# The products of p and w_ple in halves along the routing chain, and the first gather taken by feature halves

## What was changed

The products of p and w_ple each sum over two halves of p's features (k = 0 and 1). The first product now has its second half after the second router product, and the fourth has its first half after the sums of the places and its second half behind the first gather. The first gather signals each half of its features, and VectorE takes each half as it is signalled. TensorE waits for three copies, not four, ahead of the plan, starts chunk 0 on the first half of xgT, and waits for the second half and the fourth copy behind chunk 0. VectorE waits for the fourth product before it writes the unit table, which lies over w_ple. ScalarE's program is as it was.

```diff
@@ -526,7 +526,8 @@
     s_init = signal("first_scatter_zeroed")
     s_sums0 = signal("moe_sums_zeroed")
     s_sel0 = signal("first_selection_ready")
-    s_ga0 = signal("first_gathered")
+    s_ga0 = signal("first_gathered_halves", 2)
+    s_xg0 = signal("first_half_taken")
     s_sel = signal("selection_ready")
     s_selw = signal("weighted_selection_ready")
     s_ga = signal("gathered")
@@ -1222,13 +1223,14 @@
             pe.wait_ge(s_x.sem, s_x.at(L, 1))
             transpose_tile(1, x_block, 0)
             wo_product(1, 1, 3, range(KT)).then_inc(s_static_used.sem, 1)
-            def ple_product(i, bank):
+            def ple_product(i, bank, ks=range(2)):
 
                 t, f = divmod(i, 2)
-                for k in range(2):
+                for k in ks:
                     last = mm(ps[:, bank, :], pinT[:, k, t * P:(t + 1) * P], w_ple[:, k, f * 512:(f + 1) * 512],
                               start=(k == 0), stop=(k == 1))
-                last.then_inc(s_pw_p.sem, 1)
+                    if k == 1:
+                        last.then_inc(s_pw_p.sem, 1)
 
             need(J_ROUTER)
             pe.wait_ge(s_hT.sem, s_hT.at(L, 6))
@@ -1237,13 +1239,13 @@
             transpose_tile(1, x_block, 1)
             pe.wait_ge(s_wple.sem, 16 * (L + 1))
             pe.wait_ge(s_pl.sem, L + 1)
-            ple_product(0, 2)
+            ple_product(0, 2, [0])
             pe.wait_ge(s_hT.sem, s_hT.at(L, 8))
             token_major(J_ROUTER, 1, 5, 0, 36).then_inc(s_static_used.sem, 1)
 
+            ple_product(0, 2, [1])
             ple_product(1, 0)
             ple_product(2, 6)
-            ple_product(3, 7)
 
             pe.wait_ge(s_ch.sem, L + 1)
             mm(ps[:, 5, 0:E], table("before"), chosen[:, 0, :], start=True, stop=True)
@@ -1251,10 +1253,13 @@
             mm(ps[:, 5, E:2 * E], table("ones"), chosen[:, 0, :], start=False, stop=True)
             mm(ps[:, 5, 2 * E:3 * E], table("ones"), chosen[:, 0, :], start=True, stop=False)
             mm(ps[:, 5, 2 * E:3 * E], table("ones"), chosen[:, 1, :], start=False, stop=True).then_inc(s_pos_p.sem, 1)
-
-            def gather():
+            ple_product(3, 7, [0])
+
+            def gather(halfway=lambda last: None):
 
                 for k in range(KT):
+                    if k == 4:
+                        halfway(last)
                     for t in range(T):
                         last = mm(ps[:, 4 + k // 4, (k % 4) * P:(k % 4 + 1) * P], h_block(t, k),
                                   sel[:, t].rearrange("p j s -> p (j s)"), start=(t == 0), stop=(t == T - 1))
@@ -1334,16 +1339,19 @@
                     down_chunk(n)
 
             pe.wait_ge(s_sel0.sem, L + 1)
-            gather().then_inc(s_ga0.sem, 1)
-            pe.wait_ge(s_pw.sem, s_pw.at(L, 4))
+            gather(lambda last: last.then_inc(s_ga0.sem, 1)).then_inc(s_ga0.sem, 1)
+            ple_product(3, 7, [1])
+            pe.wait_ge(s_pw.sem, s_pw.at(L, 3))
             pe.wait_ge(s_sums0.sem, L + 1)
             pe.wait_ge(s_tbl.sem, L + 1)
             base = plan(pe, L, BEFORE, 0, 4096)
             last_pair = plan(pe, L, LAST, FIRST_PAIRS - 1, 4096)
             n_pairs = plan(pe, L, PAIRS_AT, FIRST_PAIRS, PAIRS_LIMIT)
-            round_start(2 * base, 0)
+            pe.wait_ge(s_xg0.sem, L + 1)
             chunk_loaded(base, 0)
             in_chunk(0)
+            round_start(2 * base, 0)
+            pe.wait_ge(s_pw.sem, s_pw.at(L, 4))
 
             pe.wait_ge(s_ex[1].sem, 192 * base + 32)
             pe.wait_ge(s_ex0.sem, 48 * (L + 1))
@@ -2220,14 +2228,17 @@
             ts(base_f[:, :], row_f[:, LAST:LAST + 1], 1.0, None, ALU.add)
             dve.drain().then_inc(s_tbl.sem, 1)
 
+            def take_gathered_half(half):
+                return tt(xgT[:, 4 * half:4 * half + 4, :], ps[:, 4 + half, :].rearrange("p (k n) -> p k n", k=4),
+                          over(col("ffn_norm")[:, 4 * half:4 * half + 4].unsqueeze(2), [P, 4, P]), ALU.mult)
+
             def take_gathered():
-                for half in range(2):
-                    last = tt(xgT[:, 4 * half:4 * half + 4, :], ps[:, 4 + half, :].rearrange("p (k n) -> p k n", k=4),
-                              over(col("ffn_norm")[:, 4 * half:4 * half + 4].unsqueeze(2), [P, 4, P]), ALU.mult)
-                last.then_inc(s_xg.sem, 1)
-
-            dve.wait_ge(s_ga0.sem, L + 1)
-            take_gathered()
+                take_gathered_half(0)
+                take_gathered_half(1).then_inc(s_xg.sem, 1)
+
+            for half, taken in enumerate((s_xg0, s_xg)):
+                dve.wait_ge(s_ga0.sem, s_ga0.at(L, half + 1))
+                take_gathered_half(half).then_inc(taken.sem, 1)
 
             a_, b_ = over_n, cum_a
             for step in (1, 2, 4, 8, 16):
@@ -2238,6 +2249,8 @@
             upto, below = a_, b_
             tt(below, upto, over_n, ALU.subtract)
             units_iota = over(iota[:, 0:OVERFLOW].unsqueeze(2), [P, OVERFLOW, E])
+
+            dve.wait_ge(s_pw_p.sem, s_pw_p.at(L, 4))
             tt(unit_of, over(upto.unsqueeze(1), [P, OVERFLOW, E]), units_iota, ALU.is_gt)
             dve.drain()
             tt(unit_lo, over(below.unsqueeze(1), [P, OVERFLOW, E]), units_iota, ALU.is_gt)
```

## What the kernel has to compute

```python
x = x + merged @ w_o
h = rmsnorm(x, ffn_norm)
group = softmax(h @ w_coarse + b_coarse); fine = h @ w_fine + b_fine     # 36 router columns
# top-1 group, top-2 experts in it -> for each token two of 32 experts, with weights
x = x + sum over the two experts of weight * ((silu(h @ w_gate_e) * (h @ w_up_e)) @ w_down_e)
x = x + sigmoid(rmsnorm(x, ple_norm) @ w_ple_gate) * (p[i] @ w_ple)
```

## Baseline

| | |
|---|---|
| time, median of 3 runs | 1745.9 us (1745.44 to 1748.64) |
| the profiled execution's own time | 1748.58 us |
| its span | 1746.8 us |
| TensorE matmul busy | 1426.0 us (82%) |
| VectorE busy | 402.5 us (23%) |
| ScalarE busy | 221.5 us (13%) |
| HBM read | 500.27 MB, 287 GB/s over the span |
| share of the chain that ended last | PE 56%, DMA 30%, SyncE's queue 8%, DVE 3% |

### One profiled run, no edit

The page is one execution under the profiler, slowest core; times in us unless marked ns, Lnnn a source line. Parts: engine busy times, 40 slices in busy tenths (PEclk is TensorE's granted clock), DMA queues, the critical chain, the costliest instruction groups (busy, mean ns, idle before and its releaser), DMA issues.

```text
span 1746.8 us, 18644 instructions
## 1 busy us (share of the span) xinstructions
PE 1426.0 (82%) x7664; PEld 815.1 (47%) x7664; DVE 402.5 (23%) x775; ACT 221.5 (13%) x420; POOL 20.4 (1%) x24
## 2 busy tenths in 40 slices
PE   7999999998656665669989999999986666665797
PEld 6756888853212221223376577887532212212233
DVE  3353514134000000001144525141330000000012
ACT  1122212020000000000212222111200000000002
POOL 0001000000000000000000010000000000000000
PEclk9999999999878787889989999999988878868899
DMA  7332043299999999999632321334999999999992
GB/s 258 122 145 97 1 144 145 97 408 388 421 421 422 422 422 422 422 422 422 262 137 104 145 97 43 131 117 146 416 393 421 422 421 422 422 422 422 424 420 115
DMA packets 96501, 502.25 MB, mean 288 GB/s; under 512 B 7938, under 2 KB 10500, under 8 KB 47028
## 3 DMA queue, kind: packets, MB, share of 16 engines
q1 hardware_dynamic: 95924, 498.79, 70.5%
q0 software_dynamic: 512, 2.56, 0.4%
HBM read 500.27 MB, written 1.05 MB: 287 GB/s over the span
## 4 chain that ended last, share of the span: by engine, by line
PE 56%; DMA 30%; SPq 8%; DVE 3%; ACT 1%; issue 1%; DVEq 1%; ACTq 0%
PE ps L1099 10%; DMA work<-in_w_up_e 9%; PE ps L770 9%; DMA work<-in_w_down_e 8%; DMA work<-in_w_gate_e 8%; SPq L645 7%; PE ps L1277 5%; PE ps L791 5%; PE ps L1118 5%; PE ps L1204 3%; DMA ring<-in_w_up_e 3%; PE ps L1286 3%; PE ps L1435 2%; PE ps L1265 2%; PE ps L1259 1%; DMA ring<-in_w_gate_e 1%
## 5 line engine op out<-in xcount | busy, mean ns | idle before, releaser
L1277 PE MATMUL ps<-work 128*32 128x512 f32 x1448 | 234.3, 800 | 166.4 <-DMA work<-in_w_gate_e 84.5
L1458 ACT ACTIVATE work<-ps 128x512 f32<-128x512 f32 (+3 forms) x200 | 104.5, 551 | 1138.2 <-PE ps L1307 422.4
L1277 PEld LDWEIGHTS ps<-work 128*32 128x32 f32 x1448 | 54.9, 141 | 339.6 <-issue 163.7
L1099 PE MATMUL ps<-hT,ring 128*128 128x256 f32 x768 | 169.1, 380 | 0.0
L770 PE MATMUL ps<-ring,hT 128*128 128x512 f32 (+2 forms) x448 | 162.8, 518 | 0.0
L1099 PEld LDWEIGHTS ps<-hT,ring 128*128 128x128 f32 x768 | 145.3, 190 | 20.9 <-issue 1.4
L1803 DVE SCALAR_TENSOR_TENSOR work<-work,ps 128x512 f32<-128x512 f32 (+1 forms) x44 | 32.4, 736 | 498.1 <-ACT work L1458 498.1
L1277 PE MATMUL ps<-ring,work 128*32 128x512 f32 x576 | 91.2, 791 | 58.6 <-DMA ring<-in_w_gate_e 30.5
L1286 PE MATMUL ps<-work 128*32 128x512 f32 x832 | 104.4, 649 | 28.6 <-DMA work<-in_w_down_e 15.5
L770 PEld LDWEIGHTS ps<-ring,hT 128*128 128x128 f32 x448 | 79.2, 190 | 73.0 <-issue 71.0
L791 PE MATMUL ps<-hT,ring 128*128 128x256 f32 x384 | 87.8, 392 | 3.0 <-DMA ring<-in_w_in 2.2
(11 more groups left out here) (292 smaller groups left out, 1119.3 us busy)
## 6 DMA issues: line engine op xcount, KB each, us to landing
work<-in_w_down_e SPq DMA_DIRECT2D x96, 1024.0 KB, 26.7
work<-in_w_gate_e SPq DMA_DIRECT2D x92, 1024.0 KB, 25.8
work<-in_w_up_e SPq DMA_DIRECT2D x88, 1024.0 KB, 26.2
ring<-in_w_in SPq DMA_DIRECT2D x26, 2048.0 KB, 7.9
ring<-in_w_up_e SPq DMA_DIRECT2D x40, 1024.0 KB, 26.5
ring<-in_w_gate_e SPq DMA_DIRECT2D x32, 1024.0 KB, 26.0
ring<-in_w_down_e SPq DMA_DIRECT2D x24, 1024.0 KB, 26.9
ring<-in_w_o SPq DMA_DIRECT2D x4, 2048.0 KB, 7.6
```

The costliest lines, as they stand in the source:

```text
L1099: last = mm(ps[:, i, b * SEQ:(b + 1) * SEQ], w[:, k, c0:c0 + P], hT[:, k, :], start=(k == 0), stop=(k == KT - 1))
L1277: last = mm(ps[CAP * j:CAP * (j + 1), bank, :], xgT[:, 4 * half + k, CAP * j:CAP * (j + 1)], block(n % RING if slot is None else slot, j, ...
L1458: return nc.scalar.activation(*args, **kw)
```

## A guess before measuring

Weight loads were taken to bound the kernel, through the gap in which the next load waits for chunk 0. Chunk 0 starting 2.4 us later in each of two layers gave 1745.9 + 4.8 = 1750.7 us, range 1747.5 to 1752.5.

## Measured

Change in run time: +0.61%.

The changed kernel takes 1758.69 us (median of 5 runs, 1756.64 to 1759.42), the kernel before 1747.67 us in the 5 runs beside it: ratio 1.0061, 95% interval 1.0049 to 1.0073. It is 11 us slower, more than twice the forecast 4.8 us.

The account below looks back on a forecast made before the run.

Parts of the forecast that it names:

- The direction and the path: Slower, chance 0.70: in each layer the late zeroing signal, then plan reads, delay chunk 0 and the next weight load.
- the gather starts about 1.3 us earlier: First gather, layer 0: with product records taken out ahead of it, it starts near 390.6 us and ends near 394.4.
- the signal of the zeroed sums comes 5.5 us later: ScalarE zeroes only after copying the fourth product, now behind the gather: signal near 398.0 us, where it came at 392.5.
- the end of chunk 0 moves the end one for one: MoE stage, each layer: weights stream without a gap after chunk 0, so its end shifts the kernel's end equally.
- the plan reads cost about 1.5 us: TensorE's three reads, hidden before in 1.46 us ahead of chunk 0, now follow the signal, about 1.5 us by that bound.
- The alternative that the prediction named: Plan reads cost only some 0.3 us, chunk 0 loses 1.2 us per layer: 1748.3 us, within 0.2% (that outcome's chance 0.23).
- nothing but the start of chunk 0 moves: Chunk 0, each layer: starts 2.4 us later, near 399.6 instead of 397.17 us in layer 0; no change of length counted.
- Taking xgT by halves gained nothing: Ahead of chunk 0: the halves are ready before the zeroing signal, so taking them separately gains nothing.

## Afterwards

### Why the prediction was right in direction and wrong in size

The forecast was 1750.7 us, 4.8 us above the 1745.9 us known for the kernel before. Measured were 1758.69 us, 11.0 us above the 1747.67 us of the kernel before beside it, so 1.8 us of the miss is the lower base. The direction and the path were right. Two steps were wrong: that TensorE's first chunk of expert weights (chunk 0) takes as long as before, so that only its start moves, and that TensorE's three register reads of VectorE's plan (three numbers that steer the expert rounds) cost at most 1.5 us. The first is the larger: it left out 1.4 and 2.1 us in the two layers, the second 0.9 and 0.7 us.

The main cause: ScalarE zeroes the MoE sums only after it has copied the fourth product of p and w_ple, and the change put that product's second half behind the first gather. TensorE waits for the zeroed sums ahead of chunk 0, and the next weight load waits for the end of chunk 0. That end came 4.5 and 5.0 us later in the two layers. In layer 0 the DMA engines stood idle for 6.8 of the ten microseconds around chunk 0 instead of 2.7. The MoE stages (from the first product with w_o to the first product with w_ple_gate behind the last expert chunk) grew by 4.5 and 5.2 us, 9.7 of the 10.5 us between the traced spans. With the zeroing moved ahead of the fourth copy, and nothing else changed, the kernel took 1745.99 us, against 1747.7 before and 1758.69 with the change.

- That the gather starts about 1.3 us earlier: right, 1.37 us.
- That the signal of the zeroed sums comes 5.5 us later, near 398.0 us: right. It came at 397.6, in an execution that reached the stage 0.3 us sooner, so 5.4 us later.
- That the end of chunk 0 moves the end one for one: right for the MoE stage. The changed kernel and its four variants show it in ten stages, each within 0.26 us. Outside the stages the executions differ by up to 4.4 us.
- That the plan reads cost about 1.5 us: too small. The step was to take the 1.46 us pause ahead of chunk 0 in the kernel before as their bound. The reads have no rows of their own, but that pause was no bound for them: with the zeroing moved ahead of the fourth copy they ran beneath products already issued, and chunk 0 followed the product before it with no idle time, 2.4 us after the plan was ready. The kernel before had its plan ready at 394.17 us, 3.0 us ahead of chunk 0 at 397.17, so its rows left room for twice the 1.46 us. Behind the late signal they cost 2.37 and 2.18 us in full; with the reads moved ahead of that wait, chunk 0 started 2.2 and 2.0 us sooner and the kernel took 1753.48 us. The alternative that the prediction named, reads of only 0.3 us, was further off. (Its own terms also add to a start near 399.5 us, 2.3 us later, where it has 399.6 and 2.4.)
- That nothing but the start of chunk 0 moves: wrong, the prediction put the length of chunk 0 at no change and gave no reason. After 5 us without work TensorE's granted clock had fallen: 0.72 of full as a mean over five microseconds, the record groups 0.86 us apart at 1.2 GHz and then 0.43 at 2.4 GHz. Chunk 0 took 4.85 and 5.54 us instead of 3.45, so 1.4 and 2.1 us more in each layer. With throw-away products filling most of the pause it took 3.46 and 3.45 us, although it began as late; that is read from the one traced execution, and the median time, 1757.58 us, does not show the gain. The forecast had 2.4 us a layer; a start 3.1 and 2.9 us later plus these gives the 4.5 and 5.0.

The Trainium skill's "TensorE: Matmul & The Clock Gate" (Part 1: The HAM clock gate) says that an idle TensorE drops to 1.2 GHz and is back at 2.4 GHz only after sustained work; this trace agrees, with its 0.86 and then 0.43 us groups after 5.11 us without work. That page would have added a term to the sum. "Perfetto Trace Analysis" in the Trainium skill (Sequencer Loop) says that a sequencer pushes engine instructions into a queue and starts control instructions in its microcode. If register reads are such control instructions, the trace with the zeroing first agrees: 2.4 us of reads lie between the plan, ready at 393.78 us, and chunk 0, which follows the product before it at 396.23 us with no idle time.

Taking xgT by halves gained nothing in the changed kernel, as forecast: VectorE had both halves at 394.75 us, ahead of the signal at 397.62. Once the signal is early it appears to gain. These rows of the kernel before are the plan and the taking of both halves in layer 0:

```profile
394.04 0.13 DVE L2220 TENSOR_SCALAR base_f<-ring 128x1 f32<-128x1 f32 x1
...
395.75 1.29 DVE L2225 TENSOR_TENSOR work<-ps,cols 128x512 f32<-128x512 f32 x2 [1.58 <-PE ps L1259]
```

Both halves were there at 397.04 us, 1.33 us behind the end of the gather, and chunk 0 started at 397.17. With the zeroing ahead of the fourth copy the second half was there 0.73 us behind the end of the gather (395.33 to 396.06) and chunk 0 started at 396.23. In that trace chunk 0 of layer 0 starts 1.93 us sooner in the stage than in the kernel before: 1.37 us is the earlier gather, and the other 0.56 us is put down to the halves. No run changed the taking alone, so this is not shown.

What stays open: 0.8 us of the span difference, what decides whether the clock falls in a short pause, and the single microseconds by which these kernels differ outside the MoE stages. The stretch from the end mark of layer 0's stage to layer 1's first product with w_o took 362.9 to 364.3 us in the six traces, with the same instructions there.

### What to carry to other kernels

Before a product is moved to a later place, look at what the engine that takes its result does next: here a cheap copy had the signal for the critical chunk queued behind it in program order. A wait in TensorE's program also holds back the register reads behind it, so reads that were hidden become part of the path (2.2 to 2.4 us here); put them ahead of the last wait. A pause is also paid after it ends, if the clock falls in it (1.4 and 2.1 us here).

### What the runs showed that was not expected

- Three register reads of plan numbers by TensorE took 2.2 to 2.4 us whenever the last signal ahead of them came after the plan (2.37 / 2.18 us in the two layers of the changed kernel, 2.40 / 2.21 with the fourth product put back ahead of the gather), and cost nothing with the zeroing moved ahead of the fourth copy, where they lay beneath products already issued.
- With the reads moved ahead of the late signal, the same 2.94 us without work left TensorE at the full clock in layer 0 and at the lower level in layer 1 (chunk 0 in 3.45 and 4.84 us, one execution); no run shows why.
